# First expert product of a streaming encoder step: 416 tokens moving, and the last prompt tile stationary against 256 columns of u

## The diff under test

A tile of `u` is now stationary for 416 moving columns (384 prompt tokens and the 32 sample tokens) in one bank. After every second tile the last 128 prompt tokens are stationary, and 256 columns of `u`, two tiles, move; the result lies by token and is stored in its own part of the activations' memory, from which the gather reads. The slots of two tiles are given back together, after this product. `LOW_EVERY` goes from 4.6 to 4.45. Three semaphores of the final norm are replaced by counts on others. Cut to its core (comments and headings after @@ are added here):

```diff
@@ sizes: 384 prompt tokens and 32 sample tokens move, the last 128 prompt tokens stand
+NF = ND + TS                       # ND = 384, TS = 32, T = 544
+E_ALL = KEYS * KEYS
-LOW_EVERY = 4.6
+LOW_EVERY = 4.45
...
-        actb = spare.place("actb", [P, GROUP, T])
+        actb = spare.place("actb", [P, GROUP, NF])
+        actp = spare.place("actp", [P, 2, 2 * P])
...
+        act_dense = act_flat[0:E_ALL * NF].rearrange("(g j p t) -> g j p t", j=GROUP, p=P, t=NF)
+        act_tokens = act_flat[E_ALL * NF:E_ALL * T].rearrange("(p g r k) -> g r p k", g=KEYS // GROUP, r=2, p=P)
@@ SyncE
+            def store_pair(g, k):
+
+                sp.wait_ge(pair_taken, g * 2 + (k + 1))
+                sp.dma_start(act_tokens[g, k], actp[:, k]).then_inc(pair_stored, 16)
+
+            def pairs_before(g, j):
+
+                if j == 0:
+                    store_pair(g - 1, 1)
+                elif j == 2:
+                    store_pair(g, 0)
+
             def first_tile(g, j, table, nxt, pooled):
...
-                sp.dma_start(d["act"][g, j], actb[:, j]).then_inc(act_stored[j], 16)
+                sp.dma_start(act_dense[g, j], actb[:, j]).then_inc(act_stored[j], 16)
+                if not pooled or j:
+                    pairs_before(g, j)
@@ TensorE
-                if pooled and j == 0:
-                    pe.wait_ge(unit_taken, NPQ * 2 + 2)
-                    as_split(bank[2:4], 0, HALVES_FIRST, unit_done, hs)
-                else:
-                    for h in range(2):
-                        unit(g * GROUP + (NPQ + j), j, h, j)
+                pe.wait_ge(unit_taken, (g * GROUP + (NPQ + j)) * 2 + 2)
+                out = bank[2 + j % 2][:, 0:NF]
+                for c in range(C):
+                    if pooled and j == 0:
+                        pe.wait_ge(xl_ready, HALVES_FIRST + c + 1)
+                    m = passes(out, us[0][j][:, c], us[1][j][:, c], hs[0][:, c, 0:NF], hs[1][:, c, 0:NF],
+                               c == 0, c == C - 1)
+                m.then_inc(tile_done, 1)
+
+            def token_products(g, k, pooled):
+
+                if not pooled:
+                    pe.wait_ge(pair_taken, g * 2 + (k - 1))
+                hi, lo = (us01, us23)[k]
+                for c in range(C):
+                    m = passes(bank[k][:, 0:2 * P], hs[0][:, c, NF:T], hs[1][:, c, NF:T], hi[:, 0:2, c], lo[:, 0:2, c],
+                               c == 0, c == C - 1)
+                m.then_inc(unit_done, 4)
...
             with pe.Fori(0, KEYS // GROUP - U1_GROUPS) as i:
                 for j in range(GROUP):
                     first_products(i + U1_GROUPS, j, False)
+                    if j % 2:
+                        token_products(i + U1_GROUPS, j // 2, False)
@@ ScalarE
             def gelu(g, j):
 
-                for h in range(2):
-                    act.wait_ge(unit_done, (g * GROUP + (NPQ + j)) * 2 + (4 + h + 1))
-                    if h == 0:
-                        act.wait_ge(act_stored[j], (g + 1) * 16)
-                    act.activation(actb[:, j, half(h)], bank[(2 * j + h + 2) % 4][:, 0:HT],
-                                   ACT.Gelu).then_inc(unit_taken, 1)
-
-            def activations(g, j):
-                next_high(g, j)
-                gelu(g, j)
+                act.wait_ge(tile_done, g * GROUP + (j + 1))
+                act.wait_ge(act_stored[j], (g + 1) * 16)
+                act.activation(actb[:, j], bank[2 + j % 2][:, 0:NF], ACT.Gelu).then_inc(unit_taken, 2)
+
+            def pair_highs(g, k):
+
+                for j in (2 * k + 1, 2 * k + 2):
+                    next_high(g, j)
+
+            def pair_gelu(g, k):
+
+                act.wait_ge(unit_done, g * 8 + (4 + 2 * NPQ + 4 * k + 4))
+                act.wait_ge(pair_stored, g * 32 + (16 * k + 16))
+                act.activation(actp[:, k], bank[k][:, 0:2 * P], ACT.Gelu).then_inc(pair_taken, 1)
 
             def groups(g, n):
                 with act.Fori(0, n) as i:
-                    for j in range(GROUP):
-                        activations(i + g, j)
+                    for k in range(2):
+                        gelu(i + g, 2 * k)
+                        gelu(i + g, 2 * k + 1)
+                        pair_highs(i + g, k)
+                        pair_gelu(i + g, k)
@@ VectorE: the order of the tokens in hx, and the addresses of the gathered activations
             for c in range(C):
-                dve.scalar_tensor_tensor(out=hx[c], in0=xT[:, c], scalar=gains[:, NORM_FFN, c:c + 1], in1=rms[:],
-                                         op0=ALU.mult, op1=ALU.mult).then_inc(hx_ready, 1)
+                for to, of in ((slice(0, ND), slice(0, ND)), (slice(ND, NF), slice(TP, T)), (slice(NF, T), slice(ND, TP))):
+                    a = dve.scalar_tensor_tensor(out=hx[c][:, to], in0=xT[:, c, of], scalar=gains[:, NORM_FFN, c:c + 1],
+                                                 in1=rms[:, of], op0=ALU.mult, op1=ALU.mult)
+                a.then_inc(hx_ready, 1)
...
-                step.link(dve.tensor_scalar(ef, ef, float(T), float(t * P), ALU.mult, ALU.add))
-                step.link(dve.tensor_scalar(ef, ef, number[rows], None, ALU.add))
+                if of:
+                    step.link(dve.tensor_scalar(ef, ef, float(NF), float(ND), ALU.mult, ALU.add))
+                    step.link(dve.tensor_scalar(ef, ef, number[rows], None, ALU.add))
+                else:
+                    step.link(dve.tensor_scalar(ef, ef, row_at[rows], None, ALU.add))
+                    step.link(dve.tensor_scalar(ef, ef, float(E_ALL * NF), None, ALU.add))
```

More of the change, by code:

```diff
@@ L240, in encoder_step @@
         act_stored = [sem(f"act_stored{j}") for j in range(GROUP)]
+        tile_done, pair_taken = sem("tile_done"), sem("pair_taken")
+        pair_stored = sem("pair_stored")
         gate_ready = sem("gate_ready")
@@ L254, in encoder_step @@
         sf_ready, sq_pooled = sem("sf_ready"), sem("sq_pooled")
-        ys_ready, xs_added, sqs_ready, sums_s_ready, rms_s_ready = (
-            sem("ys_ready"), sem("xs_added"), sem("sqs_ready"), sem("sums_s_ready"), sem("rms_s_ready"))
+        xs_added, sqs_ready = sem("xs_added"), sem("sqs_ready")
         halves = Plan(nc, plan.end)
@@ L357, in encoder_step @@
         tokf = ret.place("tokf", [P, NT])
+        row_at = ret.place("row_at", [P, 1])
         at = ret.place("at", [P, NT, TOPK])
@@ L402, in encoder_step @@
         gate_groups = table_of_gates.rearrange("(g j p t) -> g p j t", j=GROUP, p=P, t=ND)
+        act_flat = d["act"].rearrange("g j p t -> (g j p t)")
+        act_cells = act_flat.rearrange("(n one) -> n one", one=1)
+        act_dense = act_flat[0:E_ALL * NF].rearrange("(g j p t) -> g j p t", j=GROUP, p=P, t=NF)
+        act_tokens = act_flat[E_ALL * NF:E_ALL * T].rearrange("(p g r k) -> g r p k", g=KEYS // GROUP, r=2, p=P)
         over_h = Plan(nc, plan.end)
@@ L478, in _ @@
         def _(sp):
-            for s in (*act_stored, kd_stored, mk_stored, mv_stored):
+            for s in (*act_stored, pair_stored, kd_stored, mk_stored, mv_stored):
                 sp.sem_inc(s, 16)
@@ L722, in first_group @@
                     first_tile(g, j, table, nxt, pooled)
-            with sp.Fori(0, U1_GROUPS) as i:
-                first_group(i, d["u"], i + 1, True)
+            first_group(0, d["u"], 1, True)
             with sp.Fori(0, W0 - 1 - U1_GROUPS) as i:
@@ L730, in load_acts @@
             def load_acts(g, p):
-                sp.dma_start(aring[p][:], d["act"][g].rearrange("j p t -> p j t")[:, :, 0:ND]).then_inc(ag_landed[p], 16)
+                sp.dma_start(aring[p][:], act_dense[g].rearrange("j p t -> p j t")[:, :, 0:ND]).then_inc(ag_landed[p], 16)
             def load_gates(g):
@@ L766, in _ @@
                             load_acts(g - 1, (g - 1 - W0) % 2)
+            store_pair(last, 1)
             def second_tiles(q, nxt):
@@ L931, in gather_activation @@
                     out=sact[:, n:n + 1], out_offset=None,
-                    in_=d["act"].rearrange("g j p (t one) -> (g j p t) one", one=1),
+                    in_=act_cells,
                     in_offset=bass.IndirectOffsetOnAxis(ap=aidx[:, n:n + 1], axis=0),
@@ L948, in _ @@
                 pool.wait_ge(act_stored[j], 16 + 16 * (KEYS // GROUP))
+            pool.wait_ge(pair_stored, 16 + 16 * (KEYS // 2))
             for n in range(2 * CELLS_AT):
@@ L1485, in _ @@
                     key_scores(1, 8 * PH, 4 * PH + 4, PH)
+                if j % 2:
+                    token_products(0, j // 2, True)
             with pe.Fori(0, KEYS // GROUP - U1_GROUPS) as i:
@@ L1516, in _ @@
                     pe.wait_ge(unit_taken, 4 + 2 * (NPQ + KEYS))
+                    pe.wait_ge(pair_taken, KEYS // 2)
                 m = opened(b)
@@ L1541, in _ @@
                               start=True, stop=True)
-            m.then_inc(ys_ready, 1)
+            m.then_inc(y_ready, 1)
             pe.wait_ge(y_taken, 7)
@@ L1552, in _ @@
             pe.wait_ge(sf_ready, 1)
```

(41 more changed lines are left out.)

## What the kernel has to compute

```python
def one_block(hb):
    q = (hb @ w_pq).astype(jnp.float32).reshape(PEER_BLOCK, PEER_HEADS, 2, D_KEY // 2)
    s1 = jnp.einsum('tpd,pnd->tpn', q[:, :, 0], pk1.astype(jnp.float32))
    s2 = jnp.einsum('tpd,pnd->tpn', q[:, :, 1], pk2.astype(jnp.float32))
    ...
    gate = jax.nn.softmax(sc, axis=-1)
    u = jnp.take(u_tab, e, axis=0).astype(jnp.float32)
    act = jax.nn.gelu(jnp.einsum('tpkd,td->tpk', u, hb.astype(jnp.float32)), approximate=False)
    vv = jnp.take(v_tab, e, axis=0).astype(jnp.float32)
    return jnp.einsum('tpk,tpkd->td', gate * act, vv).astype(h.dtype)
```

## Baseline

| | before |
|---|---|
| time, median of 3 (lowest to highest) | 1966.11 us (1965.65 to 1966.34) |
| the profiled execution: its own time, its span | 1967.53 us, 1965.7 us |
| TensorE matmul, weight load busy | 1933.4 us (98%), 1899.0 us (97%) |
| VectorE, ScalarE, GpSimd busy | 1383.0 us (70%), 804.8 us (41%), 1080.6 us (55%) |
| share of TensorE in the chain that ended last | 93% |
| products of 128x128 by 272 columns, three rows | 3056 each, 291, 290 and 288 ns mean |

### One profiled run, no edit

One profiled execution on the slowest core, in us unless ns is written; L12 is line 12 of the kernel. 1 busy time (PEld: TensorE's weight loads), 2 busy tenths in 40 slices (PEclk: granted clock), 3 DMA queues, 4 the chain that ended last, 5 costly groups with the idle time before them and its releaser, 6 DMA issues.

```text
span 1965.7 us, 38363 instructions
## 1 busy us (share of the span) xinstructions
PE 1933.4 (98%) x13968; PEld 1899.0 (97%) x13968; DVE 1383.0 (70%) x2499; ACT 804.8 (41%) x1354; POOL 1080.6 (55%) x821
## 2 busy tenths in 40 slices
PE   8999998999999999999999999999999999999998
PEld 8999998998999999999999999999999999999997
DVE  6664666445598999999996911133358999999997
ACT  6544544334434533444444433343333333333332
POOL 1342344314334776677677677500078888888860
PEclk9999999999999999999999999999999999999998
DMA  7454423222463344344444444655579999999992
GB/s 270 143 175 155 155 92 105 76 86 67 140 194 125 110 136 133 131 131 131 137 134 136 134 131 131 233 179 185 172 260 365 387 385 388 390 386 387 384 395 104
DMA packets 186966, 391.30 MB, mean 199 GB/s; under 512 B 31600, under 2 KB 100880, under 8 KB 186768
## 3 DMA queue, kind: packets, MB, share of 16 engines
q1 hardware_dynamic: 146064, 306.22, 45.2%
q0 software_dynamic: 40832, 84.26, 11.7%
HBM read 322.25 MB, written 68.09 MB: 199 GB/s over the span
## 4 chain that ended last, share of the span: by engine, by line
PE 93%; DVE 3%; ACT 2%; DMA 1%; issue 1%; POOL 0%; DVEq 0%; ACTq 0%; SPq 0%
PE bank L1023 29%; PE bank L1025 29%; PE bank L1024 29%; PE bank L1435 1%; PE bank L1339 1%; PE bank L1367 1%; DMA wring<-in_w_x 1%; PE bank L1130 1%; PE bank L1099 1%; DVE h_lo L2528 0%; POOL h_lo L822 0%; DVE h_lo L2085 0%; DVE memn_lo L2149 0%; DVE sq_sum L2075 0%; DVE yT L2649 0%
## 5 line engine op out<-in xcount | busy, mean ns | idle before, releaser
L1023 PE MATMUL bank<-h_hi,u_hi 128*128 128x272 f32 x3056 | 888.2, 291 | 9.1 <-POOL h_lo L822 3.6
L1025 PE MATMUL bank<-h_hi,u_lo 128*128 128x272 f32 x3056 | 885.5, 290 | 0.0
L1024 PE MATMUL bank<-h_lo,u_hi 128*128 128x272 f32 x3056 | 880.2, 288 | 0.0
L1023 PEld LDWEIGHTS bank<-h_hi,u_hi 128*128 128x128 f32 x3056 | 576.7, 189 | 15.1 <-issue 7.9
L1024 PEld LDWEIGHTS bank<-h_lo,u_hi 128*128 128x128 f32 x3056 | 577.3, 189 | 0.4
L1025 PEld LDWEIGHTS bank<-h_hi,u_lo 128*128 128x128 f32 x3056 | 575.8, 188 | 0.0
L897 POOL DMA_INDIRECT scratch_gates<-total,gidx x384 | 442.7, 1153 | 169.3 <-issue 115.1
L1921 ACT ACTIVATE u_hi<-wring 128x1024 fp32r<-128x1024 f32 x271 | 286.7, 1058 | 346.6 <-PE bank L1025 299.2
L2428 DVE TENSOR_TENSOR u_lo<-wring,u_hi 128x1024 fp32r<-128x1024 f32 x252 | 307.3, 1221 | 153.0 <-ACT u_hi L1921 125.1
L813 POOL TENSOR_TENSOR u_lo<-wring,u_hi 128x1024 fp32r<-128x1024 f32 x65 | 162.9, 2510 | 333.2 <-ACT u_hi L1602 183.3
L1023 PE MATMUL bank<-w_hi,u_hi 128*128 128x384 f32 x1016 | 339.5, 334 | 0.0
(11 more groups left out here) (349 smaller groups left out, 2012.7 us busy)
## 6 DMA issues: line engine op xcount, KB each, us to landing
wring<-in_u SPq DMA_DIRECT2D x128, 512.0 KB
wring<-in_v SPq DMA_DIRECT2D x128, 512.0 KB
scratch_act<-actb SPq DMA_DIRECT2D x128, 272.0 KB, 2.1
scratch_gates<-zeros SPq DMA_DIRECT2D x64, 384.0 KB, 5.0
g<-scratch_gates SPq DMA_DIRECT2D x32, 768.0 KB, 4.8
a<-scratch_act SPq DMA_DIRECT2D x31, 768.0 KB
wring<-in_w_in SPq DMA_DIRECT2D x28, 512.0 KB, 3.7
wring<-in_w_x SPq DMA_DIRECT2D x24, 512.0 KB, 5.0
```

The lines of the kernel that those rows point to most:

```text
L1023: pe.matmul(out, whi, xhi, start=first, stop=False)
L1024: pe.matmul(out, whi, xlo, start=False, stop=False)
L1025: return pe.matmul(out, wlo, xhi, start=False, stop=last)
```

## On the chip

New time over old: 1.0016, so close to no change.

The changed kernel takes 1969.05 us (median of 20 runs, 1967.73 to 1974.09) beside 1966.22 us before (20 runs, 1965.33 to 1967.92). The ratio is 1.0016, with a 95% interval from 1.0009 to 1.0023: 2.8 us slower, where 13 us less was forecast.

The account below looks back on a forecast made before the run. TensorE was taken to bound the first expert product: 14.6 us saved over 128 tiles, less 1.5 us allowed for waits, gave a forecast of 1953 us, range 1947 to 1964 us.

Parts of the forecast that it names:

- TensorE is the bound and fewer instructions for the same 13,056 columns a tile make it cheaper: First expert product: twelve of 48 instructions go per tile, 6.03 us becomes 5.91, 14.6 us less over 128 tiles.
- the line through 272 and 384 columns: First expert product: 0.429 ns a column from 272 to 384 columns, giving an estimated 187.3 ns for 416.
- the memory products: Products of 256 columns, 21 steps from 149.55 to 152.03 us: one starts every 118.1 ns.
- the tighter ring: First expert product: four slots of u come free in pairs, refilled within 11.8 us; 1.5 us of waits allowed.
- way to the other side: Sorting stretch: VectorE late by 1.22 us at some 37 pairs adds 45 us, ending near 1997 us; slower 0.09.
- nothing else lies on the path: First expert product: all of the 14.6 us saved over 128 tiles lies on the path that sets the end.

## Afterwards

### Why the prediction was wrong

**The main cause.** The first expert product became 8.5 us cheaper (a tile starts every 5.973 us in place of 6.040), and TensorE lost some 11 us elsewhere. Just ahead of that product it stood 7.9 us in place of 2.6, because VectorE finished the gates of the first head 5.3 us later and a subtraction that TensorE needs is queued behind their scatter; 1.4 us went at half clock after that wait, and 4.7 us in four waits on VectorE's subtractions of `u`. The kernel with the new products took 1959.37 us, ratio to before 0.9957 (0.9939 to 0.9976), beside 1969.05 us with the change as it was made, once VectorE's instructions ahead of those gates were put back to those of the kernel before and two subtractions moved ahead of each wait on the exponentials. That kernel leaves out the new order of the tokens, so its result has tokens mixed up: it shows the cause and is no repair. Of the 16 us between forecast and result, by these figures, 6.1 us are the products, 3.2 us the waits on subtractions and 6.7 us the longer wait with its half clock.

**That TensorE is the bound and fewer instructions for the same 13,056 columns a tile make it cheaper** was right. The size was not: the forecast was 14.6 us and the tiles gave 8.5. A product of 416 columns starts every 189.3 ns, where the line through 272 and 384 columns had given 187.3, and one of 256 columns every 119.6 ns, where the memory products had shown 118.1. With 24 and 12 products a tile, 2.0 and 1.5 ns are 0.066 us a tile, as much as the saving that was left. The forecast was a small difference of two sums of 6 us each, and an error of 1% in one term took almost half of it.

The Trainium skill, "TensorE: Matmul & The Clock Gate", section "Back-to-back issue gap", gives an isolated product 2.5 ns beside its columns, with one column a cycle, and says itself that a stream of weight loads and products is spaced otherwise. By 2.5 ns, twelve products fewer are worth 0.03 us a tile, 3.8 us in all, as an estimate. This trace shows more for a stream: 13,056 columns at 2.4 GHz are 5.44 us and a tile of 48 products took 6.04, so 12.5 ns came on top of each, and the saving was 0.067 us a tile. It is less than twelve times 12.5 ns, since a product of 416 columns has 16.0 ns on top.

**That the waits from the tighter ring would come to 1.5 us** failed by size: they came to 4.7 us. The slots' time was reckoned as an average over the sorting stretch, and the waits come at four places where VectorE stands before ScalarE's exponentials, which ScalarE makes only after the product of a pair. VectorE then has two subtractions to catch up on with gate work between them. Doing two subtractions before each such wait took the kernel from 1969.05 to 1964.24 us and left no wait on them. The prediction's way to the other side had named such waits, but at each of some 37 pairs and 45 us in all, nearly ten times what four places cost. That the kernel before got by with the same order because one slot came free after every tile is argued, not shown: the change also set the pacing of the subtractions (`LOW_EVERY`) from 4.6 to 4.45, and no run put that back.

**That nothing else lies on the path** is the step that failed most. The prediction put all of the saving on the path that sets the end and left out, without a reason, the change's two edits to VectorE ahead of the first expert product: three instructions in place of one for each normed activation and one more for row addresses, which are small (2.1 us and 0.15 us). They stand in a chain that had no slack: VectorE's gates of the first head, GpSimd's first scatters of gates, GpSimd's subtraction for the last block of queries, TensorE's product with that block. The kernel before showed it, with TensorE standing 2.6 us at that place. In the changed kernel it stands 7.9 us. The length of the delay doesn't follow from the length of the edits: with the activations alone put back the kernel took 1968.69 us, 0.4 us less and within noise, and with the small instruction moved as well 1965.12 us (moved by itself it was not run). VectorE and GpSimd hold each other up, and where an instruction falls against GpSimd's subtractions decides it: up to those gates VectorE lost 4.8 us that way before, 7.7 us with the change, 10.0 us with the activations put back and 4.8 us with the small instruction moved too.

**That this wait is GpSimd's doing**, the first theory after the result, was only part of it. With GpSimd's scatters moved behind its subtraction the wait of 7.9 us was gone, but 3.7 us of waits for VectorE's activations came up in its place, with half clock behind them, and the time fell by only 2.4 us, to 1966.64.

### What to carry to other kernels

A saving of less than 1% on the engine that bounds a kernel is spent by waits of a few microseconds, so every edit on the way to that engine has to be followed to its next wait, the small ones on other engines too; a wait of 2.6 us in the trace of before marks a chain without slack. Buffers that come free in pairs need their refill ahead of the next long wait in the refilling engine's order, not behind it. When the sum is a difference of products of other sizes, a row of that very size is worth more than a line through its neighbours.

### What the runs showed of the hardware

Some VectorE instructions and GpSimd's subtractions exclude each other: a VectorE cast of 0.20 us took 2.26 us when it began 0.23 us after a GpSimd subtraction, ending 0.06 us after it, and a GpSimd subtraction of 2.4 us took 3.70 us when a VectorE instruction had begun 0.06 us ahead of it. VectorE's MAX8 took its 0.29 us inside such a subtraction as elsewhere. The Trainium skill, "SBUF — State Buffer", section "SBUF: two separate sides", says that the two share a pair of ports under an exclusive lock, for VectorE instructions with two inputs in SBUF or in a two-port mode, and that whoever starts first holds it for the whole instruction; the trace agrees with whoever starts first, in both directions.

What was not expected is how far the end of a stream can hang on where it falls against the other engine: counted from the first normed activation, normed activations of one instruction each let VectorE start on the first head 4.2 us sooner and left the gates of that head at 100.0 us, and moving an instruction of 0.15 us as well brought them to 94.75.

The length of a wait alone did not tell whether TensorE's clock fell behind it: the granted clock stayed at 1.00 after a wait of 2.60 us in the kernel before, and went to 0.50, the level of 1.2 GHz, after 7.95 us in the changed kernel, after 2.62 us with the scatters moved, and after 1.70 us with the normed activations and the small instruction put back.

Executions differ by when they reach VectorE's first normed activation, also where the kernels are alike up to there: it began between 528.1 and 532.1 us in the eight profiled executions, at 528.10 us in the changed kernel and at 530.55 us with the scatters moved, and the changed kernel's 20 runs span 6.4 us; why is open.
